# Every third low part of the experts' first side on GpSimd, in 68 steps of choice

## The chip, the cores and the metric

The kernel runs on one core of one Trainium2 chip. The metric is device time in microseconds (us) of one execution, the median of the runs. Engines go by the names of the profile: PE is TensorE, DVE is VectorE, ACT is ScalarE, POOL is GpSimd, SP is SyncE, which here only issues transfers.

## The reference

Two transformer blocks run over 512 tokens of width 1024 in float32: first an attention block (compressed, selected, windowed and dilated attention) with a layer of 16384 small experts, then two hybrid layers (pooling, gated linear attention, latent attention, a gated feed-forward). The change lies in the experts' layer. Cut to what matters:

```python
def peer(hn, w_q, subkeys, u, v):
    q = (xt @ w_q).reshape(T, H, 2, PEER_QDIM // 2)          # 8 heads, two halves of a query
    s = jnp.einsum('thcd,cnd->thcn', q, subkeys)             # 128 keys for each half
    s1, i1 = lax.top_k(s[:, :, 0], K)                        # K = 16
    s2, i2 = lax.top_k(s[:, :, 1], K)
    cand = (s1[..., :, None] + s2[..., None, :]).reshape(T, H, K * K)
    sc, ci = lax.top_k(cand, K)                              # 16 experts of 128 * 128 per head
    idx = e1 * PEER_NKEYS + e2                               # their numbers, out of i1, i2 and ci
    g = jax.nn.softmax(sc, axis=-1)
    a = jnp.einsum('cd,chkd->chk', xc, u[ic])                # first side: dot with u
    act = jax.nn.gelu(a) * gc
    return jnp.einsum('chk,chkd->cd', act, v[ic])            # second side: sum over v
```

## The kernel before

For 384 of the 512 tokens (`DENSE`) the kernel doesn't gather experts: it computes the first side for all 16384 of them, in 128 steps of 128 experts. One step (`Hidden.product`, L400) is a product of a piece of `u` with the tokens. A float32 product is made of three matmuls over a high and a low part of each operand (hi by hi, hi by lo, lo by hi), 8 times over the width of 1024: 24 matmuls of 128x384 a step. For the other 128 tokens (`Direct`) the chosen rows are gathered, 128 rows of `u` and then 128 of `v`, one for each place of (head, rank), and multiplied on DVE.

**The stream.** All weights of the program pass through one stream (class `Stream`) of 128x1024 pieces. SP loads piece n into one of 4 raw buffers (L355), ACT copies it with rounding into the high part (L364, 3 buffers), DVE subtracts the high part from the raw one into the low part (L372, 3 buffers), PE uses both. The high part of piece n waits until PE has used piece n-3; the low part waits for the high part; PE and the load of piece n+4 wait for the low part. `E0` is the first piece of `u`, `V0 = E0 + 128` the first of `v`. `AHEAD` is 2: in step n the parts of piece E0+n+2 are made.

**The stages of the first side.** Its 128 steps lie beside two other pieces of work. In the *choice* (`expert_choice`, the first 72 steps, `CHOICE_STEPS`), DVE finds the best keys and experts of 4 tiles of 128 tokens: MAX8, MATCH_REPLACE8 and FIND_INDEX8 (L611 to L624) and operations over 128x2048 (L673, L677, L681). A class `Pace` puts one `chunks.low` after each 3.26 us of this work, as written down in the code. POOL waits for the first tile's row numbers and then gathers 6 rows (`Direct.RING`). In the *weights* (`expert_weights`, the other 56 steps), PE builds for the 384 tokens the table of the experts' shares, in 96 quads of 4 tokens (L820), spread over all steps but the last 8: two in each of 48. For a quad ACT makes one operand (L755, L758), DVE the other (4 TENSOR_SCALAR of 128x128, L790); every second quad is taken out of PSUM by DVE (L797), the others by ACT (L764). Beside that DVE makes the 128 dot products of gathered rows of `u` with the tokens (L474), 128/56 a step, and POOL issues a new gather (L464) after each dot that has freed its buffer. In one step DVE's order is: take a quad, the operands of the step's quads, the low part, the step's dots. The order on every engine is written out by hand; nothing is scheduled.

**After it** a barrier of all engines stands, and then the second side (`expert_outputs`, 128 steps with pieces of `v`, L985) and the two layers run. They use the same stream; the change leaves their steps as they are.

Of the kernel before, what the change touches and what calls it, by code (L numbers as in the profile page):

```python
# [15 lines left out]
F32 = mybir.dt.float32  # L16
# [5 lines left out]
ALU = mybir.AluOpType  # L22
# [46 lines left out]
AT_OUT, AT_QUERIES, E0 = AT_UP + DC, AT_UP + 2 * DC, AT_UP + 3 * DC  # L69
V0 = E0 + KEYS  # L70
# [7 lines left out]
class Stage:  # L78


    def __init__(self, nc, name):
        self.nc, self.name, self.sems, self.stack = nc, name, [], ExitStack()
# [249 lines left out]
class Stream:  # L332
# [4 lines left out]
    RAW, RING, AHEAD, LOADS = 4, 3, 2, 7  # L337

    def __init__(self, nc, st, pieces):
        self.nc, self.pieces = nc, pieces  # L340
        self.raw = [st.sb(f"raw{s}", [P, D], side="right") for s in range(self.RAW)]
        self.hi = [st.sb(f"hi{s}", [P, D], F32R, side="right") for s in range(self.RING)]
        self.lo = [st.sb(f"lo{s}", [P, D], F32R, side="right") for s in range(self.RING)]
        self.arrived = [st.sem(f"arrived{s}") for s in range(self.RAW)]
        self.hi_done, self.lo_done, self.used = st.sem("hi_done"), st.sem("lo_done"), st.sem("used")

    def width(self, n):
        return self.pieces[n].shape[1]
# [1 line left out]
    def load(self, sp, n):  # L350
        if n >= len(self.pieces):
            return
        if n >= self.RAW:
            sp.wait_ge(self.lo_done, n - self.RAW + 1)
        sp.dma_start(self.raw[n % self.RAW][:, 0:self.width(n)], self.pieces[n]).then_inc(self.arrived[n % self.RAW], 16)  # L355

    def high(self, act, n):
# [4 lines left out]
        if n >= self.RING:  # L362
            act.wait_ge(self.used, n - self.RING + 1)
        self.nc.scalar.activation(self.hi[n % self.RING][:, 0:w], self.raw[n % self.RAW][:, 0:w],  # L364
                                  ACT.Copy).then_inc(self.hi_done, 1)

    def low(self, dve, n):
        if n >= len(self.pieces):
            return
        w = self.width(n)  # L370
        dve.wait_ge(self.hi_done, n + 1)
        self.nc.vector.tensor_tensor(self.lo[n % self.RING][:, 0:w], self.raw[n % self.RAW][:, 0:w],  # L372
                                     self.hi[n % self.RING][:, 0:w].bitcast(F32), ALU.subtract).then_inc(self.lo_done, 1)

    def ready(self, pe, n):
        pe.wait_ge(self.lo_done, n + 1)
        return self.hi[n % self.RING], self.lo[n % self.RING]


# [33 lines left out]
        sp.dma_start(self.a_dram[n], self.gelu[n % self.PLACES][:, :]).then_inc(self.stored[n % self.PLACES], 16)  # L413


CHOICE_STEPS = 72
AHEAD, LOADS = Stream.AHEAD, Stream.LOADS


# [79 lines left out]
DOTS_EARLY = 128  # L499


def expert_choice(nc, name, C, q, subkeys, chosen, chunks, hidden, direct, ps, ps_t):


    H2 = 2 * HEADS
    PER = CHOICE_STEPS // TT
    WIDE, NARROW = 4, 4
    CAND = WIDE * TOPK + (TOPK - WIDE) * NARROW
    with Stage(nc, name) as st:
# [21 lines left out]
        with nc.Block() as block:  # L531

            @block.sync
            def _(sp):
                sp.dma_start(keys_sb[:, :], subkeys).then_inc(keys_in, 16)
                chunks.load(sp, E0 - 1 + LOADS)
                for n in range(CHOICE_STEPS - 1):
                    hidden.store(sp, n)
                    chunks.load(sp, E0 + n + LOADS)

            @block.tensor
            def _(pe):
                def score(t):
                    if t >= 1:
                        pe.wait_ge(copied, t)
                    for side in range(2):
                        rows = slice(64 * side, 64 * side + 64)
                        for h in range(HEADS):
                            mm = nc.tensor.matmul(ps[:, side * HEADS + h, :], q[rows, h, t * P:(t + 1) * P],
                                                  keys_sb[rows, :], start=True, stop=True)  # L550
                    mm.then_inc(scored, 1)
# [10 lines left out]
                score(0)  # L562
                for n in range(CHOICE_STEPS):
                    hidden.product(pe, n)
# [8 lines left out]
            def _(act):  # L573
                def copy(t):
                    act.wait_ge(scored, t + 1)
                    if t >= 2:
                        act.wait_ge(sc_free, t - 1)
                    for b in range(4):
                        ins = nc.scalar.activation(sc[t % 2][:, 4 * b:4 * b + 4, :], ps[:, 4 * b:4 * b + 4, :], ACT.Copy)
                    ins.then_inc(copied, 1)  # L580
# [5 lines left out]
                copy(0)  # L586
                for n in range(CHOICE_STEPS):
                    t, at_step = n // PER, n % PER
# [7 lines left out]

            @block.gpsimd
            def _(pool):
                pool.wait_ge(direct.named, 1)
                for n in range(Direct.RING):  # L600
                    direct.gather(pool, n)

            @block.vector
            def _(dve):
                steps = Steps(dve, dve_steps)
                V = nc.vector
                pace = Pace(dve, chunks, 3.26, E0 + AHEAD, E0 + CHOICE_STEPS + AHEAD)

                def sixteen(n, src, src2, out, index, us):
                    for j in range(n):  # L610
# [31 lines left out]
                def places():  # L642

                    for b, (amount, op) in enumerate(((4, ALU.logical_shift_right), (15, ALU.bitwise_and),
                                                      (2, ALU.logical_shift_right), (3, ALU.bitwise_and),
                                                      (WIDE * TOPK, ALU.bitwise_and))):
                        steps.mark(V.tensor_scalar(bits[:, b, :, :], ci[:, :, :], amount, None, op))
                    steps.wait()
                    steps.after(V.tensor_copy(bits_f[:, :, :, :], bits[:, :, :, :]))
                    high, low, high4, low4, tail = (bits_f[:, b, :, :].rearrange("p h k -> p (h k)") for b in range(5))  # L650
                    steps.mark(V.scalar_tensor_tensor(out=high, in0=high4, scalar=float(WIDE - WIDE * TOPK // NARROW), in1=high,
                                                      op0=ALU.add, op1=ALU.max))
                    steps.after(V.scalar_tensor_tensor(out=low, in0=tail, scalar=-0.25, in1=low, op0=ALU.mult, op1=ALU.add))
                    steps.after(V.tensor_tensor(low, low, low4, ALU.max))
                    pace.spend(3.0)
# [47 lines left out]
def expert_weights(nc, name, C, chosen, w_dram, chunks, hidden, direct, banks, built, weighing):  # L703
# [5 lines left out]
    TILE = WT // QUAD  # L709
    first, last = CHOICE_STEPS, KEYS  # L710
    SPREAD = last - first - 8
    with Stage(nc, name) as st:
# [3 lines left out]
        minus_done, far_done, hot1_done, hot2_done, mm_done, taken_s, taken_v = (  # L716
            st.sem(x) for x in ("minus_done", "far_done", "hot1_done", "hot2_done", "mm_done", "taken_s", "taken_v"))
# [6 lines left out]
        def dots(n):  # L724
            done = [DOTS_EARLY * (step - first) // (last - first) for step in (n, n + 1)]
            return range(*done)
# [14 lines left out]
        with nc.Block() as block:  # L741
# [33 lines left out]

            @block.gpsimd
            def _(pool):
                for n in range(Direct.RING, Direct.RING + DOTS_EARLY):
                    direct.gather(pool, n)

            @block.vector
            def _(dve):
# [2405 lines left out]
```

## Time and profile before

| What | us |
|---|---|
| Median of 3 runs (4044.53 to 4063.59) | 4062.07 |
| The profiled execution's own time | 4060.71 |
| Its span, first to last instruction | 4058.9 |
| PE busy over the span | 3775.9 (93%) |
| DVE busy | 2379.7 (59%) |
| ACT busy | 1447.2 (36%) |
| POOL busy | 404.6 (10%) |
| Choice, first to last product of its 72 steps | 801 to 1114 |
| Weights, first to last product of its 56 steps | 1116 to 1458 |
| First product of the second side | 1481 |

The shares are means over a program with many stages, so they say little about this change: what counts is which engine runs without a break in the choice and in the weights, and who waits for it. Busy time of PE contains the drain of the last matmul of a run, since their ends are modelled. Durations of neighbouring DVE instructions overlap by a few hundredths of a microsecond, so that the distance from start to start is the price of one.

### The profile page before, as it was taken

Reading aid. Unit: us, or ns where it says so; the run is one execution under the profiler, and the core shown is the slowest. Engines: PE = TensorE matmul, PEld = TensorE weight load, DVE = VectorE, ACT = ScalarE, POOL = GpSimd, SP = SyncE. Lnnn points to the kernel's source line nnn. Section 1 sums busy time; section 2 is a strip of 40 time slices with the busy share of each in tenths; the row PEclk is TensorE's granted clock in tenths of the full one; section 3 lists DMA queues with packets and bytes.
Section 4 is the critical chain, followed back from the end, with each engine's and each line's share of the span. In section 5 each row is a group of like instructions: output and inputs, shape, how many; then the busy total and the mean of one; then the engine's idle time right before and its main releaser. Section 6 shows DMA issues by size and latency. Waiting matters only on the chain. (4 is left out here: it accounts for less than half of the span.)

```text
span 4058.9 us, 48282 instructions
## 1 busy us (share of the span) xinstructions
PE 3775.9 (93%) x18325; PEld 3194.0 (79%) x18325; DVE 2379.7 (59%) x4300; ACT 1447.2 (36%) x2490; POOL 404.6 (10%) x321
## 2 busy tenths in 40 slices
PE   8999999999999979999999889989998998899997
PEld 6667777799999978998987667768886776777886
DVE  3364445488899977777653465654424446555433
ACT  3232234333398823333332323432222322333221
POOL 0010000000044432232200010000000001000000
PEclk9989899999999989999999889999999989999999
DMA  3221113255599998988842222423332222332322
GB/s 127 80 63 32 37 34 112 76 195 165 176 337 381 382 349 307 322 311 314 306 136 91 61 72 71 155 73 94 91 96 73 84 65 68 99 125 79 97 90 68
DMA packets 212362, 597.91 MB, mean 147 GB/s; under 512 B 21730, under 2 KB 79748, under 8 KB 210596
## 3 DMA queue, kind: packets, MB, share of 16 engines
q1 hardware_dynamic: 175268, 460.58, 34.7%
q0 software_dynamic: 36864, 134.23, 8.8%
q8 instruction: 147, 2.41, 0.2%
q14 instruction: 83, 0.68, 0.1%
HBM read 525.00 MB, written 69.21 MB: 146 GB/s over the span
## 5 line engine op out<-in xcount | busy, mean ns | idle before, releaser
L364 ACT ACTIVATE stream_hi<-stream_raw 128x1024 fp32r<-128x1024 f32 (+1 forms) x615 | 641.6, 1044 | 1055.5 <-PE ffn_ps L2487 438.5
L372 DVE TENSOR_TENSOR stream_lo<-stream_raw,stream_hi 128x1024 fp32r<-128x1024 f32 (+1 forms) x615 | 744.7, 1211 | 389.3 <-ACT stream_hi L364 387.1
L985 PE MATMUL experts_ps<-outputs_a_hi,stream_hi 128*128 128x384 f32 x1024 | 353.8, 346 | 63.8 <-DVE outputs_a_lo L950 63.7
L400 PE MATMUL experts_ps<-h_hi,stream_hi 128*128 128x384 f32 x1024 | 349.7, 341 | 4.6 <-DVE stream_lo L372 3.0
L985 PE MATMUL experts_ps<-outputs_a_lo,stream_hi 128*128 128x384 f32 x1024 | 351.8, 344 | 0.0
L985 PE MATMUL experts_ps<-outputs_a_hi,stream_lo 128*128 128x384 f32 x1024 | 351.4, 343 | 0.0
L400 PE MATMUL experts_ps<-h_lo,stream_hi 128*128 128x384 f32 x1024 | 344.8, 337 | 0.0
L400 PE MATMUL experts_ps<-h_hi,stream_lo 128*128 128x384 f32 x1024 | 344.7, 337 | 0.0
L2485 PE MATMUL ffn_ps<-h_hi,stream_hi 128*128 128x512 f32 x704 | 287.4, 408 | 25.3 <-DVE h_lo L2522 25.3
L2485 PE MATMUL mid_ps<-h_hi,stream_hi 128*128 128x512 f32 x672 | 288.3, 429 | 24.1 <-DVE h_lo L2522 20.9
L2486 PE MATMUL ffn_ps<-h_lo,stream_hi 128*128 128x512 f32 x704 | 279.4, 397 | 0.0
L2487 PE MATMUL ffn_ps<-h_hi,stream_lo 128*128 128x512 f32 x704 | 279.3, 397 | 0.0
L2486 PE MATMUL mid_ps<-h_lo,stream_hi 128*128 128x512 f32 x672 | 271.3, 404 | 0.0
L2487 PE MATMUL mid_ps<-h_hi,stream_lo 128*128 128x512 f32 x672 | 270.4, 402 | 0.0
L464 POOL DMA_INDIRECT experts_rows<-u_rows,experts_slot_at x128 | 162.5, 1270 | 1023.9 <-DVE experts_slot_at L684 608.3
L985 PEld LDWEIGHTS experts_ps<-outputs_a_hi,stream_hi 128*128 128x128 f32 x1024 | 198.8, 194 | 68.8 <-DVE stream_lo L372 45.0
L464 POOL DMA_INDIRECT experts_rows<-v,experts_slot_at x128 | 156.9, 1226 | 422.9 <-DVE outputs_sums L492 389.3
L985 PEld LDWEIGHTS experts_ps<-outputs_a_lo,stream_hi 128*128 128x128 f32 x1024 | 198.8, 194 | 0.0
L985 PEld LDWEIGHTS experts_ps<-outputs_a_hi,stream_lo 128*128 128x128 f32 x1024 | 198.4, 194 | 0.0
L400 PEld LDWEIGHTS experts_ps<-h_hi,stream_hi 128*128 128x128 f32 x1024 | 193.2, 189 | 5.9 <-issue 4.2
L400 PEld LDWEIGHTS experts_ps<-h_lo,stream_hi 128*128 128x128 f32 x1024 | 193.3, 189 | 0.0
L400 PEld LDWEIGHTS experts_ps<-h_hi,stream_lo 128*128 128x128 f32 x1024 | 193.1, 189 | 0.0
(456 smaller groups left out, 7469.2 us busy)
## 6 DMA issues: line engine op xcount, KB each, us to landing
stream_raw<-u SPq DMA_DIRECT2D x128, 512.0 KB
stream_raw<-v SPq DMA_DIRECT2D x128, 512.0 KB
stream_raw<-l_gu SPq DMA_DIRECT2D x88, 512.0 KB
expert_hidden<-experts_gelu SPq DMA_DIRECT2D x128, 192.0 KB
expert_weights<-built SPq DMA_DIRECT2D x12, 2048.0 KB
built<-expert_weights SPq DMA_DIRECT2D x16, 1536.0 KB, 13.2
built<-expert_hidden SPq DMA_DIRECT2D x128, 192.0 KB
stream_raw<-l_gate SPq DMA_DIRECT2D x48, 512.0 KB
```

The source lines that it names most:

```text
L364: self.nc.scalar.activation(self.hi[n % self.RING][:, 0:w], self.raw[n % self.RAW][:, 0:w], ACT.Copy).then_inc(self.hi_done, 1)
L372: self.nc.vector.tensor_tensor(self.lo[n % self.RING][:, 0:w], self.raw[n % self.RAW][:, 0:w], self.hi[n % self.RING][:, 0:w].bitcast(F32) ...
L400: mm = self.nc.tensor.matmul(self.ps[n % 2], a, b[:, k, :], start=(k == 0 and m == 0), stop=(k == DC - 1 and m == 2))
L464: self.nc.gpsimd.indirect_dma_start(self.rows[n % self.RING][:, :], None, source, bass.IndirectOffsetOnAxis(ap=self.at[:, j:j + 1], axis=0 ...
L985: mm = nc.tensor.matmul(ps[d][:, DIRECT:SEQ], v, a[b % RING][:, :], start=(b == 0 and m == 0), stop=(b == KEYS - 1 and m == 2))
L2485: nc.tensor.matmul(out, hi, x_hi, start=first, stop=False)
L2486: nc.tensor.matmul(out, hi, x_lo, start=False, stop=False)
L2487: return nc.tensor.matmul(out, lo, x_hi, start=False, stop=last)
```

## The change

Low parts of the pieces E0+2, E0+5, ... E0+125 (`far`: every third piece from E0+2 up to V0) are made by POOL instead of DVE, with the same subtraction, and counted by a semaphore of their own, `far_done`. Whoever waited for `lo_done` now waits for both counts (`wait_low`): PE before a product and SP before a load, in every later stage too. In the choice POOL makes one after the other as their high parts come; its first 6 gathers move from the end of the first tile to step 34 (`2 * PER`) of its loop. In the weights POOL makes a step's low part ahead of the step's gathers. The choice has 68 steps instead of 72 and the weights 60 instead of 56, so that the 96 quads are spread over 52 steps (1 or 2 in each) and the 128 dots over 60. `Pace` goes by 3.45 us for 3.26, and passes over a piece that is POOL's.

```diff
+    def far(self, n):
+        return E0 + AHEAD <= n < V0 and (n - E0) % 3 == 2
+
+    def wait_low(self, eng, n):
+        far = sum(self.far(m) for m in range(n + 1))
+        eng.wait_ge(self.lo_done, n + 1 - far)
+        if far:
+            eng.wait_ge(self.far_done, far)
...
         if n >= self.RAW:
-            sp.wait_ge(self.lo_done, n - self.RAW + 1)
+            self.wait_low(sp, n - self.RAW)
...
+    def low_far(self, pool, n):
+        if not self.far(n):
+            return
+        w = self.width(n)
+        pool.wait_ge(self.hi_done, n + 1)
+        self.nc.gpsimd.tensor_tensor(self.lo[n % self.RING][:, 0:w], self.raw[n % self.RAW][:, 0:w],
+                                     self.hi[n % self.RING][:, 0:w].bitcast(F32), ALU.subtract).then_inc(self.far_done, 1)
+
     def low(self, dve, n):
-        if n >= len(self.pieces):
+        if n >= len(self.pieces) or self.far(n):
             return
...
     def ready(self, pe, n):
-        pe.wait_ge(self.lo_done, n + 1)
+        self.wait_low(pe, n)
...
-CHOICE_STEPS = 72
+CHOICE_STEPS = 68
...
             def _(pool):
-                pool.wait_ge(direct.named, 1)
-                for n in range(Direct.RING):
-                    direct.gather(pool, n)
+                for n in range(CHOICE_STEPS):
+                    chunks.low_far(pool, E0 + n + AHEAD)
+                    if n == 2 * PER:
+                        pool.wait_ge(direct.named, 1)
+                        for row in range(Direct.RING):
+                            direct.gather(pool, row)
...
-                pace = Pace(dve, chunks, 3.26, E0 + AHEAD, E0 + CHOICE_STEPS + AHEAD)
+                pace = Pace(dve, chunks, 3.45, E0 + AHEAD, E0 + CHOICE_STEPS + AHEAD)
...
             def _(pool):
-                for n in range(Direct.RING, Direct.RING + DOTS_EARLY):
-                    direct.gather(pool, n)
+                for n in range(first, last):
+                    chunks.low_far(pool, E0 + n + AHEAD)
+                    for row in dots(n):
+                        direct.gather(pool, Direct.RING + row)
```

On POOL, choice and weights before: six gathers, and after the barrier nothing but gathers.

```order
L464 DMA experts_rows<-u_rows,experts_slot_at 128x1024 x6
L531 UNCONDITIONAL_BRANCH
L100 ISA
L776 UNCONDITIONAL_BRANCH
L464 DMA experts_rows<-u_rows,experts_slot_at 128x1024 x122
L464 DMA experts_rows<-v,experts_slot_at 128x1024 x6
```

The same place now (the line numbers have shifted by some 17 to 22). `stream_lo` is the low part, and its subtraction on POOL has line 381.

```order
L381 TENSOR_TENSOR stream_lo<-stream_raw,stream_hi 128x1024 x12
L481 DMA experts_rows<-u_rows,experts_slot_at 128x1024 x6
L381 TENSOR_TENSOR stream_lo<-stream_raw,stream_hi 128x1024 x11
L548 UNCONDITIONAL_BRANCH
L100 ISA
L796 UNCONDITIONAL_BRANCH
L481 DMA experts_rows<-u_rows,experts_slot_at 128x1024 x2
L381 TENSOR_TENSOR stream_lo<-stream_raw,stream_hi 128x1024
L481 DMA experts_rows<-u_rows,experts_slot_at 128x1024 x6
L381 TENSOR_TENSOR stream_lo<-stream_raw,stream_hi 128x1024
L481 DMA experts_rows<-u_rows,experts_slot_at 128x1024 x6
L381 TENSOR_TENSOR stream_lo<-stream_raw,stream_hi 128x1024
```

In the choice 23 low parts have come, 12 ahead of the gathers; in the weights 19, one after each 6 or 7 gathers.

On DVE, two steps in the middle of the weights before: each is a taken quad (L797), operands of two quads (L790), a low part (L372) and its dots (L474).

```order
L797 COPY built<-experts_ps 128x128x4
L790 TENSOR_SCALAR weights_hot_0<-shared_sb,chosen 128x128 x4
L790 TENSOR_SCALAR weights_hot_1<-shared_sb,chosen 128x128 x4
L372 TENSOR_TENSOR stream_lo<-stream_raw,stream_hi 128x1024
L474 SCALAR_TENSOR_TENSOR experts_rows,experts_slot_dots<-experts_rows,experts_tokens 128x1024 x3
L797 COPY built<-experts_ps 128x128x4
L790 TENSOR_SCALAR weights_hot_2<-shared_sb,chosen 128x128 x4
L790 TENSOR_SCALAR weights_hot_0<-shared_sb,chosen 128x128 x4
L372 TENSOR_TENSOR stream_lo<-stream_raw,stream_hi 128x1024
L474 SCALAR_TENSOR_TENSOR experts_rows,experts_slot_dots<-experts_rows,experts_tokens 128x1024 x2
```

DVE there now, four steps (L819, L812, L389 and L491 are the same four lines).

```order
L819 COPY built<-experts_ps 128x128x4
L812 TENSOR_SCALAR weights_hot_2<-shared_sb,chosen 128x128 x4
L389 TENSOR_TENSOR stream_lo<-stream_raw,stream_hi 128x1024
L491 SCALAR_TENSOR_TENSOR experts_rows,experts_slot_dots<-experts_rows,experts_tokens 128x1024 x2
L819 COPY built<-experts_ps 128x128x4
L812 TENSOR_SCALAR weights_hot_0<-shared_sb,chosen 128x128 x4
L812 TENSOR_SCALAR weights_hot_1<-shared_sb,chosen 128x128 x4
L491 SCALAR_TENSOR_TENSOR experts_rows,experts_slot_dots<-experts_rows,experts_tokens 128x1024 x3
L819 COPY built<-experts_ps 128x128x4
L812 TENSOR_SCALAR weights_hot_2<-shared_sb,chosen 128x128 x4
L812 TENSOR_SCALAR weights_hot_0<-shared_sb,chosen 128x128 x4
L389 TENSOR_TENSOR stream_lo<-stream_raw,stream_hi 128x1024
```

The step whose low part is POOL's goes from its last operand straight to its dots; the first step shown has one quad only.

## Rows read from the trace of the kernel before

**Rows 1.** Busy time by engine in five stretches; columns in the first row.

```profile
core 0: us, PE busy (x) PEld busy (x) DVE busy (x) ACT busy (x) POOL busy (x), PEclk, DMA share, GB/s
801.00:1113.80 312.80, 312.80 (x1831) 311.60 (x1831) 272.02 (x931) 123.83 (x172) 5.91 (x6) 0.99 0.54 175
1000.00:1025.00 25.00, 25.00 (x146) 25.00 (x145) 23.00 (x59) 8.64 (x12) 0.00 (x0) 1.00 0.49 155
1115.80:1425.20 309.40, 298.25 (x1941) 290.40 (x1942) 307.90 (x699) 276.88 (x627) 137.71 (x109) 1.00 0.97 367
1425.20:1458.40 33.20, 30.17 (x173) 29.45 (x171) 23.95 (x36) 10.29 (x14) 19.85 (x15) 1.00 1.02 408
1458.40:1481.40 23.00, 0.23 (x3) 0.07 (x1) 8.28 (x14) 1.01 (x2) 7.39 (x6) 0.61 1.05 387
```

**Rows 2.** What DVE waited for in the choice: us in total, times, longest.

```profile
DVE stream_lo L372 <- ACT stream_hi L364: 34.3, 39, 4.2
DVE choice_best L611 <- ACT choice_sc L579: 11.1, 1, 11.1
```

**Rows 3.** DVE's groups in the quad steps: xcount, busy us, mean ns, idle before.

```profile
L474 DVE SCALAR_TENSOR_TENSOR experts_rows<-experts_rows,experts_tokens 128x1024 f32<-128x1024 f32 x109 | 128.1, 1213 | 0.0
L790 DVE TENSOR_SCALAR weights_hot<-shared_sb,chosen 128x128 f32<-128x128 f32 x384 | 102.7, 360 | 0.8 <-PEq L101 0.8
L372 DVE TENSOR_TENSOR stream_lo<-stream_raw,stream_hi 128x1024 fp32r<-128x1024 f32 x49 | 59.4, 1212 | 0.0
```

**Rows 4.** Timeline of one step of the weights on DVE: start us, duration us.

```profile
1256.38 1.21 DVE L474 SCALAR_TENSOR_TENSOR experts_rows<-experts_rows,experts_tokens 128x1024 f32<-128x1024 f32 x1
...
1257.53 0.68 DVE L797 COPY built<-experts_ps 128x512 f32<-128x512 f32 x1
1258.13 2.14 DVE L790 TENSOR_SCALAR weights_hot<-shared_sb,chosen 128x128 f32<-128x128 f32 x8
...
1260.19 1.21 DVE L372 TENSOR_TENSOR stream_lo<-stream_raw,stream_hi 128x1024 fp32r<-128x1024 f32 x1
1261.33 1.21 DVE L474 SCALAR_TENSOR_TENSOR experts_rows<-experts_rows,experts_tokens 128x1024 f32<-128x1024 f32 x1
```

**Rows 5.** Timeline of the same steps on PE and POOL; idle before in brackets.

```profile
1253.25 2.16 PE L820 MATMUL experts_ps<-weights_hot 128*128 128x128 f32 x16 [0.91 <-issue]
...
1256.72 1.68 POOL L464 DMA_INDIRECT experts_rows<-u_rows,experts_slot_at  x1 [3.01 <-DVE experts_rows L474]
...
1258.71 0.94 POOL L464 DMA_INDIRECT experts_rows<-u_rows,experts_slot_at  x1 [0.30 <-issue]
```

**Rows 6.** DVE and POOL at work together at three other places, timeline.

```profile
250.39 1.29 POOL L2106 TENSOR_TENSOR y_nsa<-z,const_sb 128x512 f32<-128x512 f32 x1 [6.26 <-DVE z L2133]
250.62 0.69 DVE L2139 TENSOR_TENSOR y_nsa<-first_ps,const_sb 128x512 f32<-128x512 f32 x1 [0.31 <-PE first_ps L1968]
251.35 0.89 DVE L2142 TENSOR_TENSOR z<-y_nsa 128x512 f32<-128x512 f32 x1
251.64 0.72 POOL L2109 TENSOR_TENSOR rope_ccos<-rope_cnorm,const_sb 128x31 f32<-128x31 f32 x1
...
2364.32 5.74 POOL L1510 TENSOR_TENSOR y<-y 128x512 f32<-128x512 f32 x4 [328.04 <-DVE y L1549]
2366.90 2.00 DVE L372 TENSOR_TENSOR stream_lo<-stream_raw,stream_hi 128x768 fp32r<-128x768 f32 x1
...
2665.91 6.27 POOL L2508 TENSOR_TENSOR m_rows<-m_rows,m_rstd 128x512 f32<-128x512 f32 x4 [255.55 <-POOLq L101]
2665.92 3.46 DVE L2511 TENSOR_TENSOR m_rows<-m_rows,m_rstd 128x512 f32<-128x512 f32 x2 [0.81 <-PEq L101]
```

**Rows 7.** One line of POOL: min/median/max ns, first and last start us.

```profile
L2106 POOL TENSOR_TENSOR y_nsa<-z,const_sb x18: 1263/1277/1293, 176.7 to 268.7; 128x512 f32<-128x512 f32 x18
```

**Rows 8.** The last dot of the weights and the first product of the second side.

```profile
1464.95 1.22 DVE L474 SCALAR_TENSOR_TENSOR experts_rows<-experts_rows,experts_tokens 128x1024 f32<-128x1024 f32 x1 [0.47 <-DMA experts_rows<-u_rows,experts_slot_at]
...
1481.36 0.66 PE L985 MATMUL experts_ps<-outputs_a_hi,stream_hi 128*128 128x384 f32 x1 [22.77 <-DVE outputs_a_lo L950]
```

More of the change, by code:

```diff
@@ L344, in __init__ @@
         self.arrived = [st.sem(f"arrived{s}") for s in range(self.RAW)]
-        self.hi_done, self.lo_done, self.used = st.sem("hi_done"), st.sem("lo_done"), st.sem("used")
+        self.hi_done, self.lo_done, self.far_done, self.used = (st.sem(x) for x in ("hi_done", "lo_done", "far_done", "used"))
+    def far(self, n):
[5 more added lines that the diff above has]
+            eng.wait_ge(self.far_done, far)
     def width(self, n):
```

## The prediction

> **What bounds the kernel now.** I read the busy time by stretches first, then DVE's waits and groups, then single steps in the timeline. In the choice the reader is to see that PE has work in all of 312.8 us [rows 1]: 146 matmuls in 25 us, so a step of 24 takes 25 / 146 x 24 = 4.11 us. DVE is busy for 272.0 of those 312.8 us, and what it waits for is ACT's high part (34.3 us in 39 waits), which itself waits for PE's steps, and 11.1 us once, at the start [rows 2]. PE bounds the choice, and DVE has 34 us to spare in it.
>
> In the 48 steps of the weights that have quads it is the other way round: DVE is busy for 307.9 of 309.4 us, PE for 298.3 [rows 1], and PE stands idle before quads, up to 0.9 us [rows 5]. DVE's price of each thing, from one start to the next [rows 4]: a dot 1.15 us (1256.38 to 1257.53), the copy of a quad 0.60, the operands of two quads 2.06, a low part 1.14. With 109 dots [rows 3] that makes 109 x 1.15 + 96 x 1.03 + 48 x 1.14 + 48 x 0.60 = 125.4 + 98.9 + 54.7 + 28.8 = 307.8 us: the whole stretch is DVE's own work. The DMA engines are nearly full there as well (0.97, 367 GB/s), but no dot waited for its row (idle 0.0 before L474 [rows 3]), and 408 GB/s are reached in the last eight steps [rows 1].
>
> **The choice, four steps shorter.** 4 x 4.11 = 16.4 us less, if PE still bounds it. DVE's own work there is 312.8 - 34.3 - 11.1 = 267.4 us. 25 low parts leave it (72 before, 47 of 70 pieces now): 267.4 - 25 x 1.14 = 238.9, and with the 11.1 at the start 250 us, against PE's 296.4. What POOL costs it by collisions (below) is at most 23 low parts x 2.4 = 55 us, which would be 305, 9 us over PE; but most of DVE's choice has one tensor to read at a time, and I take 23 x 0.7 = 16 us, which the 46 us of room hide. The six gathers that move to step 34 are not needed before the weights, some 34 steps later: nothing.
>
> **The weights, four steps longer, by PE.** PE's work in a step without quads is 4.11 us; (298.3 - 48 x 4.11) / 96 = 1.05 us is a quad. 52 steps with quads: 52 x 4.11 + 96 x 1.05 = 314.5 us. That is the floor; it was 298.3.
>
> **The weights by DVE.** In those 52 steps stand 110 dots (128 x 52 / 60), the same 96 quads and 48 copies, and 35 low parts (17 of 52 are POOL's): 126.5 + 98.9 + 28.8 + 39.9 = 294.1 us. Taken alone that is 20 us under PE's floor, and the stage would be PE's.
>
> **What POOL's subtraction costs DVE.** This decides the case. First its length, which no row shows at 1024 elements: a two-input operation over 512 takes POOL 1.277 us [rows 7]. One over 31 elements took 0.72 [rows 6], though DVE was at work in its first 0.6 us. If all of the 0.72 were a fixed price, 1024 elements would take 1.9 us; if nothing were fixed, 2.55. I take 2.4, since the 0.72 is mostly waiting (DVE's own operation ended at 252.24, 0.12 before it). The Trainium skill ("GPSIMD Engine Reference", "Elementwise — side-by-side cycle accounting") has 4497 ns for a tensor_tensor of 2048 float32; from there to our 1277 ns at 512 a straight line gives 2.35 us at 1024, an estimate that would change the sum by about 1 us.
>
> Second, what DVE does meanwhile. Where POOL works through four operations of 128x512 (6.27 us for 4, 1.57 each instead of 1.28), DVE needs 3.46 us for two that read two tensors of SBUF; an operation of that size that reads PSUM and one tensor of SBUF takes 0.69 us within a POOL operation [rows 6]. The low part itself, over only 768 elements, takes 2.00 us beside POOL, against 1.21 over 1024 alone [rows 6, 3]. So the two engines exclude each other, one instruction at a time, where DVE reads two tensors of SBUF. Low part and dot both do; copies out of PSUM and the quads' operands read one. No row shows an accumulating dot against a POOL subtraction. The Trainium skill ("SBUF — State Buffer", "Who interferes with whom") states the rule: a DVE instruction with two SBUF inputs contends with a GpSimd instruction that reads SBUF, and the later one blocks fully until the first is done. By it the dot is caught too; without it, the sum would be that of the first rival.
>
> Third, where it falls. Call D the end of a step's last dot, 1257.53 in [rows 4]. POOL's gather that started at 1256.72 is held until that dot is over and ends at D + 0.87, the next runs to D + 2.12 [rows 5], and 0.3 us later, at about D + 2.4, the subtraction starts (its high part is there since the step before). DVE is through copy and operands at D + 2.66 and in a step of POOL's goes on with dots. POOL was first by 0.25 us and holds them until D + 4.8: 2.15 us lost. Is POOL a little late, or has the step one quad only, then the first dot passes and the second waits for the full 2.4. I take 2.2 us, for 1.14 us of work saved: each low part that POOL makes costs DVE 1.06 us more than it brings. At 1.9 us of POOL's time it would be 1.7, at 2.55 it would be 2.35, and if dots are not caught it is 0. Behind the held dot stand the next step's quads, for which PE waits as it does now.
>
> DVE's sum is then 294.1 + 17 x 2.2 = 331.5 us for 52 steps, over PE's 314.5, and the stretch grows by 331.5 - 307.8 = 23.7 us.
>
> **The rest of the weights and behind.** In the last 8 steps (33.2 us, little more than 8 x 4.11) DVE is busy for 24.0 [rows 1] and two of POOL's parts fall there, 2.3 us more: hidden, or 2 us if the cover is gone. From PE's last step to its first of the second side 23 us pass at 387 GB/s [rows 1], of which DVE's last dot takes 7.7 (to 1466.2) and transfers the rest [rows 8]; I leave it. The second wait that each later product and load of the stream gets stands ahead of a product that had one or two already; a step that has two of them runs without a gap in the choice [rows 1]: nothing.
>
> **Sum.** -16.4 + 23.7 = +7.3 us. On the profiled execution, 4060.7 us (span 4058.9), this makes 4068.0. The execution is 1.4 us below the median of the runs; I predict 4068 us. A change of under 0.5% (20 us) either way can hardly be told from none for this kernel, whose three runs lie 19 us apart.
>
> **Rivals.**
> 1. *The dots are not caught.* Then PE's floor of 314.5 us holds where 309.4 stood: -16.4 + 5.1 = -11.3, and DVE no longer ends 7.7 us behind PE, which brings 0 to 5 us more if transfers don't fill it: 4049 to 4044, say 4048. For it: no row has a dot beside a POOL subtraction, and no gather has ever slowed a dot (mean 1213 ns [rows 3]). Against: the low part with the same kind of operands was slowed.
> 2. *All of DVE is shut out, and the choice passes to DVE* (slower). POOL's part takes 2.55 us and holds MAX8, FIND_INDEX8 and the operands as well. In the choice 250 + 23 x 2.55 = 308.7 us against 296.4, 12.3 us more; in the weights 17 x (2.55 - 2.2) = 6.0. 4068 + 18 = 4086. It decides from about 2.0 us a part in the choice (46 us of room over 23). Against: the operation from PSUM that wasn't slowed [rows 6].
> 3. *It doesn't do what it says*: POOL, in order behind gathers that wait for dots, brings its low parts late and PE waits for them. The part is done at D + 4.8, and PE needs it at the start of its next step but one; with 6.2 us a step that is over 4 us early. Should it be late by 2 us each time, 19 x 2 = 38 us: 4106. I give it little.
>
> **How the numbers follow.** Forecast 0.60 (its own range 4059 to 4074, by 1.7 to 2.4 us a collision and 2 us for the last steps), first rival 0.18, second 0.12, third 0.03; 0.07 for a second side whose transfers fall otherwise, both ways. With the three runs' scatter on all of it the range 4046 to 4084 holds 8 in 10. Faster by over 0.5% is under 4041.8, beyond even the first rival's middle: 0.08. Slower by over 0.5% is over 4082.4: most of the second rival, the third, a part of the rest: 0.15. Within 0.5%: 0.77.
>
> **What would show it.** POOL's subtraction at 2.3 to 2.5 us. Dots with a mean well over 1213 ns, about one in seven of them at 3.3 us or more. DVE still busy without a break in the steps with quads, some 6.4 us each, and PE idle before quads by more than the 11 us of now. The choice at 296 us from first to last product with PE full. Dots at 1213 ns throughout, and PE full in the weights, would show the forecast wrong and the first rival right; DVE without waits for ACT in the choice, and PE idle there, the second.

## The result, and the profile after

The changed kernel takes 4080.35 us (median of 5 runs, 4076.55 to 4084.96), the kernel before on the same chip 4056.7 us (5 runs, 4044.53 to 4063.59): ratio 1.0056, 95% interval 1.0041 to 1.0071. That is 23.6 us slower, where 7.3 us were forecast. The time lies inside the range that was given, near its upper end. The profiled execution took 4077.77 us, its span is 4076.0: 17.1 us over the span before. The other 6.5 us are where the two profiled executions lie about their medians (2.6 us below, 4.0 above).

Busy time by stretches of the changed kernel: the choice, the steps with quads, the last steps of the first side, the gap, the second side. Columns are PE, PE's weight load, DVE, ACT, POOL, then PE's clock, DMA share and GB/s.

```profile
core 0: us, PE busy (x) PEld busy (x) DVE busy (x) ACT busy (x) POOL busy (x), PEclk, DMA share, GB/s
797.50:1093.50 296.00, 296.00 (x1735) 294.80 (x1735) 250.14 (x904) 118.02 (x164) 66.32 (x29) 0.99 0.57 175
1095.50:1434.60 339.10, 312.74 (x2016) 308.18 (x2017) 337.39 (x683) 280.52 (x635) 180.43 (x125) 0.98 0.93 342
1434.60:1469.90 35.30, 33.87 (x195) 33.07 (x193) 25.61 (x36) 10.61 (x15) 25.12 (x17) 1.00 0.98 382
1469.90:1493.40 23.50, 0.28 (x3) 0.07 (x1) 8.43 (x14) 1.01 (x2) 7.44 (x6) 0.57 1.05 385
1493.40:2093.40 600.00, 559.43 (x3072) 555.21 (x3073) 435.23 (x532) 198.36 (x259) 163.90 (x122) 0.95 0.86 300
```

Beside [rows 1] the choice has gone from 312.8 to 296.0 us with PE full in both. The steps with quads have gone from 305.7 us to 339.1: +33.4, and DVE is busy for 337.4 of them. The stretch before is taken here from 1115.8 to the end of the last quad at 1421.5; the one in [rows 1] ends 3.7 us later, inside the last eight steps. Cut at the quad, it reads:

```profile
1115.80:1421.50 305.70, 294.55 (x1919) 286.70 (x1920) 304.20 (x693) 276.57 (x627) 135.91 (x107) 1.00 0.97 366
```
 From the last quad to the last product it takes 35.3 for 36.9 us, the gap 23.5 for 23.0, the second side 600.0 for 595.9. The first product of the first side started at 797.5 for 801.0, which lies ahead of anything the change touches, and what follows the second side took 1.0 us more. Sum: -3.5 - 16.8 + 33.4 - 1.6 + 0.5 + 4.1 + 1.0 = +17.1.

DVE's groups in the steps with quads, and POOL's subtraction over the whole first side; columns of the last row are min/median/max ns, then the first and the last start.

```profile
L812 DVE TENSOR_SCALAR weights_hot<-shared_sb,chosen 128x128 f32<-128x128 f32 x383 | 143.1, 456 | 0.0
L491 DVE SCALAR_TENSOR_TENSOR experts_rows<-experts_rows,experts_tokens 128x1024 f32<-128x1024 f32 x109 | 133.9, 1264 | 0.0
L819 DVE COPY built<-experts_ps 128x512 f32<-128x512 f32 x47 | 32.0, 680 | 0.8 <-PE experts_ps L842 0.8
...
L381 POOL TENSOR_TENSOR stream_lo<-stream_raw,stream_hi x42: 2356/2398/4433, 800.7 to 1453.3; 128x1024 fp32r<-128x1024 f32 x42
```

POOL needs 2.40 us, as taken. The dots are a little longer (1264 ns for 1213 in [rows 3]); the surprise is the quads' operands, 143.1 us for the 102.7 of [rows 3]. Their longest instruction took 3.16 us, the median one 0.335. Of POOL's 17 parts in this stretch 15 met the operands and 2 met a dot, in steps that had one quad only. One step of each kind shows why. The timeline of two steps, first one without a part of POOL's, then one with it:

```profile
1253.73 2.15 DVE L812 TENSOR_SCALAR weights_hot<-shared_sb,chosen 128x128 f32<-128x128 f32 x8
...
1259.22 0.68 DVE L819 COPY built<-experts_ps 128x512 f32<-128x512 f32 x1
1259.82 4.80 DVE L812 TENSOR_SCALAR weights_hot<-shared_sb,chosen 128x128 f32<-128x128 f32 x8
1260.41 0.94 POOL L481 DMA_INDIRECT experts_rows<-u_rows,experts_slot_at  x1 [0.30 <-issue]
1261.37 2.40 POOL L381 TENSOR_TENSOR stream_lo<-stream_raw,stream_hi 128x1024 fp32r<-128x1024 f32 x1
1262.40 1.05 PE L842 MATMUL experts_ps<-weights_hot 128*128 128x128 f32 x8
1264.55 1.21 DVE L491 SCALAR_TENSOR_TENSOR experts_rows<-experts_rows,experts_tokens 128x1024 f32<-128x1024 f32 x1
1264.72 1.13 PE L842 MATMUL experts_ps<-weights_hot 128*128 128x128 f32 x8 [1.27 <-issue]
```

In the prediction's terms D, the end of a step's last dot, is 1259.22 here. The subtraction starts at D + 2.15, at once behind the gather, while DVE is in the operands, and the 8 TENSOR_SCALAR take 4.80 us instead of 2.15: 2.65 us lost, 2.40 of POOL's and 0.25 around it. The dots, for which the prediction let the collision wait, then find POOL done. Where the step had four operands instead of eight, the dot was under way and was held:

```profile
1180.80 1.10 DVE L812 TENSOR_SCALAR weights_hot<-shared_sb,chosen 128x128 f32<-128x128 f32 x4
1181.82 4.00 DVE L491 SCALAR_TENSOR_TENSOR experts_rows<-experts_rows,experts_tokens 128x1024 f32<-128x1024 f32 x1
1182.33 2.40 POOL L381 TENSOR_TENSOR stream_lo<-stream_raw,stream_hi 128x1024 fp32r<-128x1024 f32 x1
```

That dot took 4.00 us for 1.21, which is 2.79 us lost.

### The profile page after: what moved, and what is told of

Its sections match the earlier page's. It is cut to its first block and busy times, and to the rows that moved or that the text cites. A ratio compares the mean times of both kernels' runs of the same rounds, so it can differ in the third digit from the quotient of the medians.

```text
span 4076.0 us, 48873 instructions
## 1 busy us (share of the span) xinstructions
PE 3778.2 (93%) x18325; PEld 3200.7 (79%) x18325; DVE 2388.0 (59%) x4258; ACT 1446.6 (35%) x2490; POOL 528.4 (13%) x363
## 5 line engine op out<-in xcount | busy, mean ns | idle before, releaser
L389 DVE TENSOR_TENSOR stream_lo<-stream_raw,stream_hi 128x1024 fp32r<-128x1024 f32 (+1 forms) x573 | 693.6, 1211 | 396.9 <-ACT stream_hi L373 394.0
L481 POOL DMA_INDIRECT experts_rows<-v,experts_slot_at x128 | 172.2, 1345 | 410.4 <-DVE outputs_sums L509 378.5
L381 POOL TENSOR_TENSOR stream_lo<-stream_raw,stream_hi 128x1024 fp32r<-128x1024 f32 x42 | 105.5, 2513 | 752.4 <-ACT stream_hi L373 752.1
```

Of the source, the lines that this page charges most:

```text
L381: self.nc.gpsimd.tensor_tensor(self.lo[n % self.RING][:, 0:w], self.raw[n % self.RAW][:, 0:w], self.hi[n % self.RING][:, 0:w].bitcast(F32) ...
L481: self.nc.gpsimd.indirect_dma_start(self.rows[n % self.RING][:, :], None, source, bass.IndirectOffsetOnAxis(ap=self.at[:, j:j + 1], axis=0 ...
```

## The experiments

*Theory A*, ahead of the first four: each part that POOL makes in the weights stops DVE for about 2.8 us and saves it 1.14, while the new step counts are a gain. Against it stood three rivals: the longer weights stage loses by itself (*B*); the second count that PE and SP wait for costs time in all later stages (*C*); somebody waits for POOL's late low part, and the collision isn't what costs (*D*). The 2.8 us come out of the changed kernel's own trace, so the first four test where they come from and whether they add up. Each number is the median; the kernel before of the same chip and call is in brackets.

**1. Only the steps (68 and 60), no part on POOL.**

```diff
-CHOICE_STEPS = 72
+CHOICE_STEPS = 68
-                pace = Pace(dve, chunks, 3.26, E0 + AHEAD, E0 + CHOICE_STEPS + AHEAD)
+                pace = Pace(dve, chunks, 3.45, E0 + AHEAD, E0 + CHOICE_STEPS + AHEAD)
```

> The kernel before with 68 steps of choice (60 of weights) and pace 3.45, every low part on DVE. Theory A (POOL's subtraction costs DVE about 2.8 us of standing still for 1.14 us saved in the weights, the step counts are a gain): choice 296 us, first side 10 us shorter than before (657 to 647), because DVE needs 313.5 us and PE 314.5 us in the 52 steps with quads; total 8 to 14 us under before, second side unchanged at about 596. Rival B (the longer weights stage itself loses): at least 10 us over before, with DVE's dots and operands at their old durations.

Measured: 4045.85 us (4056.85), ratio 0.9972, 0.9959 to 0.9984: 11.0 us faster. The two stretches of the weights, and the groups of DVE in the first:

```profile
1096.00:1407.30 311.30, 307.58 (x2017) 303.05 (x2017) 310.21 (x699) 280.82 (x635) 139.55 (x108) 1.00 0.97 371
1407.30:1440.60 33.30, 33.30 (x194) 33.06 (x193) 26.24 (x40) 10.54 (x15) 20.49 (x15) 1.00 1.02 410
1440.60:1464.60 24.00, 0.39 (x4) 0.10 (x2) 8.39 (x15) 1.01 (x2) 7.38 (x6) 0.55 1.05 386
...
L790 DVE TENSOR_SCALAR weights_hot<-shared_sb,chosen 128x128 f32<-128x128 f32 x384 | 103.4, 361 | 0.8 <-PEq L101 0.8
L474 DVE SCALAR_TENSOR_TENSOR experts_rows<-experts_rows,experts_tokens 128x1024 f32<-128x1024 f32 x110 | 129.6, 1214 | 0.0
L372 DVE TENSOR_TENSOR stream_lo<-stream_raw,stream_hi 128x1024 fp32r<-128x1024 f32 x52 | 63.1, 1213 | 0.9 <-ACT stream_hi L364 0.9
```

DVE, with all 52 low parts its own, has 126.5 + 98.9 + 28.8 + 52 x 1.14 = 313.5 us of work by the prediction's prices; the stretch took 311.3 and DVE is busy for 310.2 of it. So the prices of DVE's own work hold within 2 us, and the step count alone, which came with the change, gains. Rival B is out. What POOL's parts cost is the changed kernel against this one: 4080.35 - 4045.85 = 34.5 us, though the two were timed on different chips; in the profiled executions 4077.77 - 4043.96 = 33.8. Of these 27.8 lie in the steps with quads (339.1 for 311.3) and 2.0 in the last steps; 3.6 lie in the second side, which no experiment explains.

**2. POOL's parts in the choice alone.**

```diff
     def far(self, n):
-        return E0 + AHEAD <= n < V0 and (n - E0) % 3 == 2
+        return E0 + AHEAD <= n < E0 + CHOICE_STEPS + AHEAD and (n - E0) % 3 == 2
```

> The changed kernel with POOL's low parts in the choice only (23 of 42), the weights' all on DVE. Theory A: within 3 us of e1, 8 to 14 us under before, since the choice has room for what collisions there cost. Rival C (the second count that PE and SP wait for costs time in all later stages): 5 us or more over e1, in the second side and the layers.

Measured: 4043.75 us (4056.85), ratio 0.9968, 0.9954 to 0.9982: the same as experiment 1 within its scatter. The 23 parts of the choice and the second count in each later wait cost nothing that shows, and the loss comes with the parts of the weights. Its second side takes 595.5 us and what follows it 1981.9, as before. Rival C is out.

**3. The collision without its use.** Experiment 1, and in the weights POOL subtracts the tokens from themselves into a spare tile, where the change has its low part; DVE still makes every low part.

```diff
+                for n in range(first, last):
+                    if n + AHEAD < KEYS and (n + AHEAD) % 3 == 2:
...
+                        pool.wait_ge(chunks.hi_done, E0 + n + AHEAD + 1)
+                        nc.gpsimd.tensor_tensor(spare[:, :], direct.tokens[:, :], direct.tokens[:, :], ALU.subtract).then_inc(spared, 1)
+                    for row in dots(n):
+                        direct.gather(pool, Direct.RING + row)
```

> e1 with 19 subtractions of 128x1024 on POOL at the places where the changed kernel has its low parts, of a tile that nobody waits for into a spare one; every low part stays on DVE. It measures the collision by itself. Theory A: each costs DVE 2.77 us (47.0 us of excess over 17 in the changed kernel), so the steps with quads take 313.5 + 47 = 360 us and the total is 44 to 48 us over e1. Rival D (what costs is that somebody waits for POOL's late low part, not the collision): within 5 us of e1.

Measured: 4081.62 us (4056.85), ratio 1.0062, 1.0042 to 1.0082: +35.8 over experiment 1, less than the 44 to 48 expected. Groups in the steps with quads, then one step's timeline:

```profile
L799 DVE TENSOR_SCALAR weights_hot<-shared_sb,chosen 128x128 f32<-128x128 f32 x384 | 136.3, 438 | 0.8 <-PEq L101 0.8
L474 DVE SCALAR_TENSOR_TENSOR experts_rows<-experts_rows,experts_tokens 128x1024 f32<-128x1024 f32 x110 | 129.5, 1214 | 0.0
L372 DVE TENSOR_TENSOR stream_lo<-stream_raw,stream_hi 128x1024 fp32r<-128x1024 f32 x52 | 67.7, 1302 | 0.9 <-ACT stream_hi L364 0.9
...
1265.27 4.31 DVE L799 TENSOR_SCALAR weights_hot<-shared_sb,chosen 128x128 f32<-128x128 f32 x8
1266.82 1.90 POOL L786 TENSOR_TENSOR weights_spare<-experts_tokens 128x1024 f32<-128x1024 f32 x1
```

The miss has a cause: with one tile as both inputs POOL took 1.90 us, not 2.40. One collision costs 4.31 - 2.15 = 2.16 us, again POOL's time and 0.26. Over 17 parts the operands gave up 136.3 - 103.4 = 32.9 us and the low parts 67.7 - 63.1 = 4.6, which makes 37.5 of the 38.6 us by which the stretch grew (349.9 for 311.3). Nobody waits for this subtraction, so rival D is out too. The dots stand at 1214 ns: hardly any of the loss falls on them, since here a low part stands ahead of them in a step with one quad. The one at 1184.61 took 3.52 us for 1.21.

**4. The change with its 72 steps.**

```diff
-CHOICE_STEPS = 68
+CHOICE_STEPS = 72
-                pace = Pace(dve, chunks, 3.45, E0 + AHEAD, E0 + CHOICE_STEPS + AHEAD)
+                pace = Pace(dve, chunks, 3.26, E0 + AHEAD, E0 + CHOICE_STEPS + AHEAD)
```

> The changed kernel with the old step counts, 72 and 56, and pace 3.26. Theory A: DVE was the bound of the 48 steps with quads and gains 1.14 and loses 2.77 us at 16 of them: 26 us over before, total 22 to 30 us over it; the choice unchanged at 313 us. Rival B: no slower than the changed kernel, under 24 us over before.

Measured: 4081.27 us (4056.85), ratio 1.0059, 1.0036 to 1.0082: +24.4, as expected. By the totals the 11 us that 68 steps bring don't show beside POOL's parts, since the changed kernel takes 4080.35. By the first side they do: it takes 684.6 us here, 672.3 in the changed kernel, 657.3 before and 642.4 in experiment 1, so the parts cost 27.3 us at 72 steps and 29.9 at 68. Part of what makes up for it is that this profiled execution began its first side 5.5 us earlier (792.0 for 797.5) and had a gap and a second side 4 us shorter together; why, isn't shown.

**5. Half the parts in the weights (every sixth).**

```diff
-        return E0 + AHEAD <= n < V0 and (n - E0) % 3 == 2
+        return E0 + AHEAD <= n < V0 and (n - E0) % (3 if n < E0 + CHOICE_STEPS + AHEAD else 6) == 2
```

> The changed kernel with every sixth piece instead of every third on POOL in the weights: 8 of its subtractions fall into the 52 steps with quads instead of 17. Theory A: DVE's sum there is 313.5 + 8 x (2.77 - 1.14) = 326.5 us, 10 to 11 us over e1's stretch, and the total about that of the kernel before (-3 to +4 us). Rival E (the cost is not per collision but a change of rhythm, once POOL is in the weights at all): as slow as the changed kernel, 20 us or more over before.

Measured: 4059.44 us (4059.13), ratio 1.0002, 0.9989 to 1.0016. The first side takes 657.8 us, between 642.4 (experiment 1) and 672.3 (the change): 8 parts cost 15.4 us in the steps and 17 cost 29.9, so each costs its share, and there is no change of rhythm once POOL takes part at all.

**6. POOL only writes.** Experiment 3 with its subtraction replaced.

```diff
-                        nc.gpsimd.tensor_tensor(spare[:, :], direct.tokens[:, :], direct.tokens[:, :], ALU.subtract).then_inc(spared, 1)
+                        nc.gpsimd.memset(spare[:, :], 0.0).then_inc(spared, 1)
```

> e3 with a memset of the 128x1024 spare tile on POOL, which reads nothing, for the subtraction. Theory F (DVE's operands of quads, TENSOR_SCALAR, use both of DVE's ports and are shut out by anything that POOL does in SBUF): the TENSOR_SCALAR group has maxima of 2.1 us plus nearly the memset's length, and the total is up to 19 times that length over e1. Rival G (only a POOL operation that reads stops DVE): TENSOR_SCALAR and dots at e1's durations, total within 5 us of e1.

Measured: 4063.69 us (4059.13), ratio 1.001, 0.9997 to 1.0023; the first side is 661.5 us for experiment 1's 642.4. Groups in the steps with quads and one step's timeline:

```profile
L799 DVE TENSOR_SCALAR weights_hot<-shared_sb,chosen 128x128 f32<-128x128 f32 x384 | 124.9, 465 | 0.8 <-PEq L101 0.8
L474 DVE SCALAR_TENSOR_TENSOR experts_rows<-experts_rows,experts_tokens 128x1024 f32<-128x1024 f32 x109 | 128.3, 1213 | 0.0
L786 POOL MEMSET weights_spare<- 128x1024 f32 x17 | 16.5, 968 | 0.0
...
1258.45 3.40 DVE L799 TENSOR_SCALAR weights_hot<-shared_sb,chosen 128x128 f32<-128x128 f32 x8
1259.97 0.96 POOL L786 MEMSET weights_spare<- 128x1024 f32 x1
```

A POOL instruction that reads nothing stops the operands too: 3.40 - 2.15 = 1.25 us for 0.96 us of POOL. So it is not POOL's reading that stops them; TENSOR_SCALAR, with one tensor to read, ran beside neither of the two POOL computations tried here. The dots are another matter. In the last eight steps one ran beside a memset that had started ahead of it, and took its usual time:

```profile
1434.29 0.97 POOL L786 MEMSET weights_spare<- 128x1024 f32 x1
1434.54 1.21 DVE L474 SCALAR_TENSOR_TENSOR experts_rows<-experts_rows,experts_tokens 128x1024 f32<-128x1024 f32 x1
```
 The Trainium skill ("SBUF — State Buffer", "Who interferes with whom") says that tensor_scalar, when its operands meet certain conditions, can enter a mode that takes the port pair shared with GpSimd, and that whoever comes second then blocks fully. The operands' 3.40 us for 2.15 agree. The prediction took one sentence of that section, on two inputs, and passed over this one.

**7, 8. Without POOL, 64 and 60 steps.** As experiment 1, with `CHOICE_STEPS` 64 and a pace of 3.66, then 60 and 3.91.

> e1 with 64 steps of choice (64 of weights) and pace 3.66, no low part on POOL. Theory A: PE is the bound of both stages; DVE needs 320 us in 56 steps with quads against PE's 331, so the first side is 0 to 4 us shorter than e1's 642.4 and the total 11 to 15 us under before. If DVE can't finish the choice in 64 steps (269 us of work and start against PE's 280), PE waits at its end and the total is over e1's.

> e7 with 60 steps of choice and pace 3.91, no low part on POOL. In e7 PE is full in both stages (279.4 of 279.4 us, 316.4 of 316.4) and DVE is too in the weights (315.7). Theory H (PE's floor is reached in e7): total within 4 us of e7's if DVE can do the choice in 60 steps; it needs 254 us and 11 of start against PE's 263.5, so PE should wait 2 to 8 us at its end or at turns, and the total is 0 to 8 us over e7. Rival I (DVE, full in e7's weights, still holds PE back): 4 us or more under e7.

Measured: 64 steps 4034.4 us (4059.13), ratio 0.994, 0.9923 to 0.9956; 60 steps 4034.31 us (4057.59), ratio 0.9943, 0.9928 to 0.9958. That is 24.7 and 23.3 us faster than before: the first well over the 11 to 15 expected, the second level with the first, as expected. Of 64 steps the stretches choice, steps with quads, last steps, and of 60 the steps with quads:

```profile
799.60:1079.00 279.40, 279.40 (x1640) 278.14 (x1640) 260.22 (x923) 112.28 (x156) 5.91 (x6) 0.99 0.55 174
1081.00:1401.40 320.40, 320.39 (x2112) 319.63 (x2113) 318.75 (x710) 285.21 (x643) 144.74 (x111) 1.00 0.98 375
1401.40:1434.60 33.20, 33.20 (x194) 33.20 (x193) 25.42 (x37) 10.74 (x15) 21.41 (x15) 1.00 1.03 410
...
1067.90:1405.70 337.80, 337.77 (x2208) 336.64 (x2209) 325.30 (x715) 290.09 (x651) 143.21 (x112) 1.00 0.97 369
```

With 64 steps PE and DVE both work nearly without a break. With 60 PE still does and DVE has 12.5 us to spare, so that row gives PE's price of a quad anew: (337.8 - 60 x 4.11) / 96 = 0.95 us (0.94 by the 64 steps). The prediction's 1.05 is too high for two reasons. Its stretch ran 3.7 us into the last steps; cut at the last quad, as shown above, the same sum gives (294.55 - 48 x 4.11) / 96 = 1.01. The rest is that PE stood idle between runs there, so that the drain of a run, which a following run would have covered, counted as work; that share is argued, not measured. Against experiment 1 the first side is only 7.4 us shorter (635.0 for 642.4). The gap is 3.4 us shorter and the second side 6.7 (589.7 for 596.4); why the second side is, I don't know.

**9, 10. The best of both: POOL in the choice, 60 and 56 steps.** Experiment 2 with 60 steps and a pace of 3.91, 56 and 4.19.

> e8 with every third low part of the choice on POOL (20 parts), none in the weights. Theory A: this is where POOL helps: DVE's choice falls to about 231 us of own work, 11 of start and under 10 of collisions, 252 us against 263.5, so the choice is PE's again, with 263 to 265 us from first to last product, and the total is under e8's by what PE waited there. If collisions in the choice cost as much as in the weights (2.8 us each, 56 us), it is over e8 instead.

> e9 with 56 steps and pace 4.19. PE's choice takes 247 us, DVE's 227 of own work, 11 of start and about 8 of collisions: even. Theory A: the choice at 247 to 252 us and the total within 5 us of e9, since the weights are PE's in both.

Measured: 4043.06 us (4057.59), ratio 0.9965, 0.9952 to 0.9977, and 4051.58 us, ratio 0.9986, 0.9973 to 0.9998. Both misses: they are 8.8 and 17.3 us slower than 60 steps without POOL. Experiment 9's profiled execution was its fastest (4031.49 us, below the 4034.11 of experiment 8's) and began its first side 10.3 us earlier, so the totals of the profiles mislead; its choice takes 269.7 us for 263.4, and the whole first side 642.6 for 636.5, in experiment 10 652.4. Once the choice is short enough for DVE to matter, collisions cost there too. With 56 steps, near the end of the choice:

```profile
1043.12 2.29 DVE L697 TENSOR_TENSOR choice_picked<-choice_sc,choice_at_f 128x2048 f32<-128x2048 f32 x1
1045.45 3.26 DVE L389 TENSOR_TENSOR stream_lo<-stream_raw,stream_hi 128x1024 fp32r<-128x1024 f32 x1
...
1043.21 4.41 POOL L381 TENSOR_TENSOR stream_lo<-stream_raw,stream_hi 128x1024 fp32r<-128x1024 f32 x1 [13.30 <-ACT stream_hi L373]
...
1048.81 0.66 PE L417 MATMUL experts_ps<-h_hi,stream_hi 128*128 128x384 f32 x1 [3.19 <-issue]
```

DVE's operation over 2048 holds POOL's part until about 1045.4 (it ends at 1047.6, after 4.41 us), that part holds DVE's next low part to 1048.7, and PE starts 0.1 us behind it, after 3.19 us without work. Matched against the same groups of experiment 8, DVE's instructions in the choice are 10.7 us longer in the changed kernel (23 parts on POOL), 17.9 in experiment 9 and 19.3 in experiment 10 (20 or so parts each), for some 22 us of low parts taken from it. So in those two DVE gets back only some 4 us in all, while PE waits where a held low part comes late (above). Even in the choice POOL's help gained no time in any of these kernels; it only didn't hurt where PE covered it.

## Why the prediction was right or wrong

**The choice, -16.4 us: right.** Measured -16.8, with PE full. POOL's collisions there were put at 16 us and came to 10.7, hidden as the prediction said. MAX8 and the other searches were not held at all: of 128 MAX8 over 128x128 the longest took 0.30 us, the median one 0.28, and 48 of them ran beside a part of POOL's. The move of the first six gathers and the second count cost nothing (experiment 2).

**POOL's subtraction, 2.4 us: right** (2.40).

**DVE's own sum, 294.1 us without collisions: right to 2 us.** Experiment 1 tests its prices: 313.5 us by them, 311.3 measured. The kernel before shows the same excess, 307.8 for 305.7; the prediction took the 307.8 for a match since it set them against a stretch cut 3.7 us late.

**PE's floor, 314.5 us: wrong.** The step that failed is "1.05 us is a quad": at 0.95 the floor is 52 x 4.11 + 96 x 0.95 = 304.9 us. It did not touch the forecast, since DVE was over either, but it made the first rival too slow, and hid that more steps could come out of the choice (experiments 7 and 8).

**The collision, 2.2 us each: the step that failed, though the time fell within the range.** That the two engines exclude each other and that this decides the case held. The size rested on two readings. First, "copies out of PSUM and the quads' operands read one", so that POOL would only be met at the dots. The operands don't pass (experiments 3 and 6). Of the copies no run shows it: each took 680 ns, but none met a computation of POOL's, as POOL was in its gathers then. "Read one tensor" was not enough to tell: MAX8 passes and TENSOR_SCALAR doesn't. Second, the 0.3 us ahead of POOL's instruction: a gather waits that long behind a gather, the subtraction follows in 0.02 (1261.35 to 1261.37). The first reading weighs more: a start at D + 2.4, with operands until D + 2.66, would by the same rows have met their end and held it for the full length, though no run has that start. Each collision costs POOL's length and 0.25 us or a little more: 17 x 2.65 = 45.1 us for the 17 x 2.2 = 37.4 of the sum. The rows agree: operands 143.1 us and one missing of 0.3, against 103.4, dots 133.9 against 109 x 1.178 = 128.4, together 45.5. Against experiment 1 the stretch grew by 27.8 us although 17 low parts left DVE, which makes 27.8 + 17 x 1.14 = 47.2 us or 2.8 each, so some 2 us are not in the rows of either group.

Put into the prediction's own line, 294.1 + 45.1 = 339.2 us; measured 339.1. That it fits to 0.1 is luck: 294.1 is 2 us too high, and 45.1 is 2 us too low. The stretch grew by 33.4 us and not 23.7. Of the 9.7 between them 7.7 is the collisions and 2.1 the 307.8 that was really 305.7. With both, +7.3 becomes +17.1, the difference of the two spans, and that too is partly luck, since the rest happens to cancel: -3.5 ahead of the first side, -0.4 in the choice, -1.6 in the last steps, +0.5, +4.1 and +1.0 behind them.

Of the signs that were named, POOL's 2.40 us, the choice at 296.0, DVE without a break, and PE's idle time before quads (25.7 us for 11) came. The one that pointed at the dots did not: 2 of 109 took 3.3 us or more, not one in seven.

**The last steps and the gap: small, as said**, but -1.6 and +0.5 us for 0 to 2 and 0. The eight last steps before were not the 33.2 us of the prediction's row but 36.9, 3.0 of them PE's wait for two low parts of DVE. Why DVE's tail of 7.7 us changes nothing wasn't tested apart.

**The second side** is 600.0 us, 4.1 longer than before and 1.5 above the longest of the ten experiments (589.7 to 598.5). Experiment 3, with collisions at the same places of the first side, has 594.7, so they don't explain it. What sets it stays open.

**The rivals.** The first (dots not caught) is wrong: the two dots that a part of POOL's met took 4.0 us for 1.21. Few were met, since the operands were caught ahead of them, which no row of before could show. The second had the operands caught, and that part came; but MAX8 and FIND_INDEX8 weren't held, and DVE still waits for ACT's high parts for 39.1 us in 24 waits in the choice, so the choice did not pass to DVE. The third is out: PE waited for POOL's part once, for 0.2 us. What PE waits for in the steps with quads (waits: us in total, times, longest):

```profile
PEld experts_ps L842 <- issue: 28.7, 17, 2.7
PE experts_ps L842 <- issue: 25.7, 14, 2.5
ACT built L784 <- PE experts_ps L842: 15.9, 16, 2.9
```

Before it was 13.1 us in 11 waits of PEld, the longest 1.2. The long ones now stand before quads whose operands were stopped: behind 14 of the 15 such collisions the second quad of the step came 0.8 to 2.7 us late.

## What to carry to other kernels

Before moving work from DVE to POOL, price each DVE instruction that runs meanwhile as if it waited for all of POOL's: here 2.65 us lost for 1.14 saved. By these runs the move can pay only where DVE's neighbours are ones that the trace has shown to pass, or where DVE waits anyway, and then there is little to gain. Test the parts of a bundled change one by one: four steps fewer of choice gained 11 us by themselves (eight, which the change did not try, 24.7), and the POOL parts that came with the four turned the gain into a loss.

## What the runs showed of the hardware

- **The hand-over.** What eight TENSOR_SCALAR lose beside one POOL instruction is its length and, in most of the 45 collisions of the three kernels, 0.25 to 0.30 us more: 2.65 for 2.40, 2.16 for 1.90, 1.25 for 0.96. A dot lost 2.79 for 2.40, a low part 2.31 for 1.90 (3.52 for 1.21), which is 0.4 more.
- **Who is stopped.** TENSOR_SCALAR over SBUF by a POOL subtraction and by a memset; a dot (two inputs in SBUF) by a subtraction (up to 4.01 us for 1.21), but not by a memset (1.21 us for the four dots that ran beside one, for 0.3 to 0.7 us); MAX8 and a TENSOR_REDUCE over 2048 (2.28 us, longest 2.29) not by a subtraction. The exclusion works both ways: behind DVE's operation over 2048 POOL's subtraction took 4.41 us for 2.40.
- **PE's clock.** In a few of the changed kernel's steps the idle time before a quad also cost PE its clock. Stretches of 2 us, the columns as above, and what PE did:

```profile
1240.00:1242.00 2.00, 1.25 (x11) 1.01 (x9) 2.00 (x2) 1.67 (x4) 1.98 (x2) 1.00 1.05 420
1242.00:1244.00 2.00, 0.21 (x2) 0.24 (x3) 2.00 (x5) 1.97 (x6) 0.82 (x1) 1.00 1.08 413
1244.00:1246.00 2.00, 2.00 (x12) 2.00 (x12) 2.00 (x5) 1.97 (x6) 0.90 (x1) 0.61 0.92 274
1246.00:1248.00 2.00, 2.00 (x8) 2.00 (x7) 2.00 (x5) 0.17 (x1) 1.70 (x2) 0.54 0.73 221
1248.00:1250.00 2.00, 2.00 (x14) 2.00 (x13) 2.00 (x9) 0.00 (x0) 1.00 (x2) 1.00 0.81 283
...
1243.79 1.44 PE L842 MATMUL experts_ps<-weights_hot 128*128 128x128 f32 x8 [2.53 <-issue]
```

  After 2.53 us idle the granted clock falls from 1.00 to about half, 2.4 to 1.2 GHz, is there for most of 4 us (1244 to 1248), and comes back. It showed behind 3 of the 17 collisions, each with 2.53 us of idle time; two others with as much showed no fall. PE is not the bound there, and DVE waited only 0.8 us for a quad in the whole stretch, so it cost next to nothing.
